# Spreading 1/rms through DRAM, spacing out the loads of phase 2, and moving its transposes

## What was changed

For tiles 1 to 7, 1/rms is written to DRAM (`r_scr`, four values a partition) and read back broadcast to all partitions into `rbc`; the diagonals, their matmuls, the bank and ScalarE's copy are gone. Token rows go to partitions as `(p h)` so that the read-back is in token order; the statistics of tiles 2 to 7 start one step earlier. `w_out` and `w_pg` are loaded in four pieces each in steps 67 to 74, the other loads of phase 2 move among and behind them. In phase 2 the transposes of a tile and ScalarE's copy of them move from behind the gate of the tile before to between its two halves.

```diff
 def stats_step(t):
-    return 8 * (t - 1) - 2
+    return 8 * (t - 1) - 3
...
-SPREAD = {4: 1}
+SPREAD = {3: 1}
...
+                def spread_rstd(j):
+                    e.wait_ge(p_rs, 2 * j)
+                    e.dma_start(out=r_scr[j], in_=stat1[:, 1, j, :]).then_inc(d_rw, 16)
+                    e.wait_ge(d_rw, 16 * j)
+                    e.wait_ge(v_h, 8 * j)
+                    e.dma_start(out=rbc[:], in_=r_scr[j].rearrange("p h -> (p h)").partition_broadcast(128)).then_inc(d_rb, 16)
...
                     if q == NQ + GLAG:
                         filled1(e, "ga", NQ - 1)
                         e.wait_ge(d_scrw, 48)
-                        e.dma_start(out=w_out[:], in_=scr_wout).then_inc(d_wout, 16)
                         for b in range(2):
                             e.wait_ge(d_m[b], 16 * 4)
                         load_m(0)
-                        load_x(0)
-                    if q == NQ + GLAG + 1:
-                        load_x(1)
-                        e.dma_start(out=w_pg[:], in_=scr_wpg).then_inc(d_wpg, 16)
-                    if q == NQ + GLAG + 2:
+                    if NQ + GLAG <= q < NQ + GLAG + 4:
+                        k = 2 * (q - NQ - GLAG)
+                        e.dma_start(out=w_out[:, k:k + 2], in_=scr_wout[:, k:k + 2]).then_inc(d_wout, 16)
+                    if q in (NQ + GLAG + 1, NQ + GLAG + 2):
+                        load_x(q - NQ - GLAG - 1)
+                    if q == NQ + GLAG + 3:
                         filled1(e, "i", NQ - 1)
                         e.dma_start(out=g2b[:], in_=g2_d.partition_broadcast(128)).then_inc(d_g2b, 16)
-                        e.dma_start(out=w_pe[:], in_=scr_wpe).then_inc(d_wpe, 16)
-                    if q == NQ + GLAG + 3:
-                        e.wait_ge(a_ss, 4 * NT - 4)
-                        e.dma_start(out=fg[:], in_=fg_d.partition_broadcast(128)).then_inc(d_fg, 16)
+                    if NQ + GLAG + 4 <= q < NQ + GLAG + 8:
+                        k = 2 * (q - NQ - GLAG - 4)
+                        e.dma_start(out=w_pg[:, k:k + 2], in_=scr_wpg[:, k:k + 2]).then_inc(d_wpg, 16)
+                    if q == NQ + GLAG + 6:
                         e.wait_ge(v_h, 8 * NT)
                         load_x(2)
+                    if q == NQ + GLAG + 8:
+                        e.dma_start(out=w_pe[:], in_=scr_wpe).then_inc(d_wpe, 16)
+                        e.wait_ge(a_ss, 4 * NT - 4)
                         load_x(3)
+                        e.dma_start(out=fg[:], in_=fg_d.partition_broadcast(128)).then_inc(d_fg, 16)
...
-                def spread_rstd(j):
-                    bank, full = claim1(e, "rb", j)
-                    e.wait_ge(p_dg, 4 * j)
-                    for h in range(4):
-                        ins = e.matmul(bank[:, h * 128:(h + 1) * 128], lhsT=ones[:], rhs=dgr[:, h, :], start=True, stop=True)
-                    ins.then_inc(full, 1)
...
                         for h in range(2):
+                            if h == 1 and t <= NU:
+                                turn(t - 1)
                             bank, full = claim2(e, "g%d" % h, i)
...
-                    if 1 <= t <= NU:
-                        i = t - 1
-                        e.wait_ge(v_n2, i + 1)
-                        if i >= 2:
-                            e.wait_ge(a_t2, i - 1)
-                        for k in range(8):
-                            ins = e.transpose(tp[i % 2][:, k, :], x1n[i % 3][:, k * 128:(k + 1) * 128], ident[:])
-                        ins.then_inc(pe_t2, 1)
+                    if t == 1:
+                        turn(0)
...
-                    if i == 0:
-                        e.wait_ge(a_rb, j + 1)
+                    if i == 0 and j == 0:
+                        e.wait_ge(a_rb, 1)
+                    elif i == 0:
+                        e.wait_ge(d_rb, 16 * j)
```

More of the change, by code:

```diff
@@ L56, in ring1 @@
         names = []
-        if q in SPREAD:
-            names.append(("rb", SPREAD[q]))
         if q < NQ:
@@ L107, in build_program @@
     fg_d = dt("final_g", [D], F32, kind="ExternalInput").ap()
+    r_scr = dt("r_scr", [NT, 128, 4], F32).ap()
     m_scr = dt("m_scr", [NT, 8, 128, T], BF16).ap()
@@ L144, in build_program @@
             rbc = sb1("rbc", [128, T], F32)
-            dgr = sb1("dgr", [128, 4, 128], F32)
             pw = sb1("pw_sb", [128, 4, 128], BF16)
@@ L209, in build_program @@
         a_s0, v_s0, a_ln = sem("a_s0"), sem("v_s0"), sem("a_ln")
-        a_ss, p_rs, p_dg, a_rb, v_h = sem("a_ss"), sem("p_rs"), sem("p_dg"), sem("a_rb"), sem("v_h")
+        a_ss, p_rs, d_rw, d_rb, a_rb, v_h = [sem(n) for n in "a_ss p_rs d_rw d_rb a_rb v_h".split()]
         p_xs, a_xs, a_c3, p_ha, v_cv, a_xcb = [sem(n) for n in "p_xs a_xs a_c3 p_ha v_cv a_xcb".split()]
@@ L234, in build_program @@
             emptied1["pp", q] = v_mb, q + 1
-        for j in range(NT):
-            emptied1["rb", j] = a_rb, j + 1
+        emptied1["rb", 0] = a_rb, 1
         for g in range(NQ // 2):
@@ L293, in load_xin @@
                 def load_xin(i):
-                    seq, r0 = rows2(i)
+                    seq, r0 = rows2(i // 4 * 4)
+                    src = x_d[seq, r0:r0 + T, :].rearrange("(p h) d -> h p d", h=4)[i % 4]
                     if i < 8:
-                        e.dma_start(out=rows[i - 4][:], in_=x_d[seq, r0:r0 + U, :]).then_inc(d_row[i - 4], 16)
+                        e.dma_start(out=rows[i - 4][:], in_=src).then_inc(d_row[i - 4], 16)
                         return
@@ L302, in load_xin @@
                         e.wait_ge(a_ss, i - 4)
-                    e.dma_start(out=xin[:], in_=x_d[seq, r0:r0 + U, :]).then_inc(d_xin, 16)
+                    e.dma_start(out=xin[:], in_=src).then_inc(d_xin, 16)
                 def load_xT(j, i):
@@ L371, in _ @@
                             load_xin(i + 1)
+                    if q in SPREAD:
+                        spread_rstd(SPREAD[q])
                     if j >= 1 and j + 1 < NT:
@@ L449, in rstd @@
                     e.tensor_tensor(out=dst, in0=dst, in1=col(MH).broadcast_to([128, n]), op=ALU.pow).then_inc(p_sem, 1)
[L451 to L456, removed]
-                    for h in range(4):
-                        e.tensor_scalar(out=dgr[:, h, :], in0=identf[:], scalar1=stat1[:, 1, j, h:h + 1], scalar2=None,
-                                        op0=ALU.mult).then_inc(p_dg, 1)
                 def halo_in(q):
@@ L505, in _ @@
                     if q in RSTD:
-                        rstd_diag(RSTD[q])
+                        t = RSTD[q]
+                        rstd(stat1[:, 0, t, :], stat1[:, 1, t, :], a_ss, 4 * t, p_rs, t - 1, 4)
                     if q < NQ:
@@ L600, in _ @@
                     p, r, n, g = q - GLAG, q - RLAG, q - MLAG, q // 2
-                    if q in SPREAD:
-                        spread_rstd(SPREAD[q])
                     if q < NQ:
@@ L651, in _, with turn @@
                         project("pp", n, w_p[n % 3][:, 8:12], yb[jm % 2], 4)
-                emptied_by_phase1(e, 6)
-                emptied_by_phase1(e, 7)
+                def turn(i):
+                    e.wait_ge(v_n2, i + 1)
+                    if i < 2:
+                        emptied_by_phase1(e, 6 + i)
+                    else:
+                        e.wait_ge(a_t2, i - 1)
+                    for k in range(8):
+                        ins = e.transpose(tp[i % 2][:, k, :], x1n[i % 3][:, k * 128:(k + 1) * 128], ident[:])
+                    ins.then_inc(pe_t2, 1)
                 for t in range(NU + 2):
@@ L657, in _ @@
                         if t == 0:
-                            e.wait_ge(d_wout, 16)
+                            e.wait_ge(d_wout, 64)
                         if t % 2 == 0:
@@ L670, in _ @@
                         if i == 0:
-                            e.wait_ge(d_wpg, 16)
+                            e.wait_ge(d_wpg, 64)
                             e.wait_ge(d_wpe, 16)
                         for h in range(2):
+                            if h == 1 and t <= NU:
+                                turn(t - 1)
                             bank, full = claim2(e, "g%d" % h, i)
@@ L708, in square @@
                                  accum_out=stat1[:, 0, i // 4, i % 4:i % 4 + 1]).then_inc(a_ss, 1)
[L710 to L714, removed]
                 e.dma_start(out=cst[:, 0:NCST], in_=cst_d).then_inc(d_cst, 16)
@@ L741, in _ @@
                             e.activation(out=be[i % 3], in_=be[i % 3], func=AF.Sqrt, scale=-1.0, bias=1.0).then_inc(a_sq, 1)
-                    if q in SPREAD:
-                        spread(SPREAD[q])
                     if q < NQ:
@@ L802, in _, with keep_turned @@
                         e.activation(out=xcb[q % 2][:], in_=bx[q % 4], func=AF.Copy).then_inc(a_xcb, 1)
+                def keep_turned(i):
+                    e.wait_ge(pe_t2, i + 1)
+                    if i >= 3:
+                        u = use2["g1", i - 3]
```

(6 more changed lines are left out.)

## What the kernel has to compute

```python
h = rmsnorm(x, norm_g)                        # x: (16, 2048, 1024) f32
z = h @ w_in                                  # 1024 -> 5120
xa, ga, xb, gb, ma, mb = jnp.split(z, split_points, axis=-1)
ya = rg_lru(causal_depthwise_conv(xa)) * silu(ga)
yb = multiscale_pool(xb) * silu(gb)
x = x + (sigmoid(ma) * (ya @ w_proj_lru) + sigmoid(mb) * (yb @ w_proj_pool)) @ w_out
x = x + sigmoid(rmsnorm(x) @ w_ple_gate) * (p @ w_ple_proj)
return rmsnorm(x)
```

## The kernel as it stood

| | before |
|---|---|
| time, median (lowest) | 1120.34 us (1118.95) |
| profiled execution, time and span | 1118.41 us, 1116.9 us |
| TensorE busy | 1045.0 us, 94% |
| VectorE busy | 867.5 us, 78% |
| ScalarE busy | 714.8 us, 64% |
| GpSimd busy | 418.8 us, 38% |
| chain that ended last | PE 63%, DVE 10%, issue 8%, DMA 6%, ACT 6%, POOL 4% |

### Profiler output for the unedited kernel

The page is one execution under the profiler, slowest core; times in us unless marked ns, Lnnn a source line. Parts: engine busy times, 40 slices in busy tenths (PEclk is TensorE's granted clock), DMA queues, the critical chain, the costliest instruction groups (busy, mean ns, idle before and its releaser), DMA issues.

```text
span 1116.9 us, 19292 instructions; the slowest of 8 cores (1109.1 to 1116.9 us)
## 1 busy us (share of the span) xinstructions
PE 1045.0 (94%) x4954; PEld 479.3 (43%) x4954; DVE 867.5 (78%) x1171; ACT 714.8 (64%) x1133; POOL 418.8 (38%) x642
## 2 busy tenths in 40 slices
PE   2777799999999999999999999999989999999994
PEld 0333344444444444444444444444434444444442
DVE  4598898788888979978987996887235777777775
ACT  2888777777777777776787677774114455555553
POOL 5555535344333543433344342341002333333331
PEclk9988899999999999999999999999989999999998
DMA  8999254374537322241241211111943555555542
GB/s 167 215 186 191 87 123 121 112 96 132 151 58 154 117 89 76 76 133 58 77 133 38 76 58 38 58 39 57 274 151 105 162 160 178 167 156 173 180 139 79
DMA packets 70332, 135.12 MB, mean 121 GB/s; under 512 B 6080, under 2 KB 34880, under 8 KB 69824
## 3 DMA queue, kind: packets, MB, share of 16 engines
q1 hardware_dynamic: 58256, 112.74, 32.0%
q0 software_dynamic: 11824, 21.11, 13.3%
q10 hardware_dynamic: 144, 0.04, 0.0%
HBM read 126.65 MB, written 33.03 MB: 143 GB/s over the span
## 4 chain that ended last, share of the span: by engine, by line
PE 63%; DVE 10%; issue 8%; DMA 6%; ACT 6%; POOL 4%; SPq 1%; DVEq 0%; ACTq 0%; POOLq 0%
PE ps L582 56%; DVE th L1000 3%; DVE xr L991 3%; ACT junk L832 3%; PE qs L664 2%; PE ps L619 2%; DMA xT<-xT 2%; DVE xr L1003 2%; POOL stat L446 2%; PE qs L678 2%; POOL stat L449 2%; DMA w_p<-scr_wp 1%; DMA be<-xT 1%; DMA xin<-x 1%; SPq L343 1%
## 5 line engine op out<-in xcount | busy, mean ns | idle before, releaser
L582 PE MATMUL ps<-hT,w_f_sb 128*128 128x512 bf16 x1536 | 364.6, 388 | 3.7 <-DVE hT L850 3.1
L582 PEld LDWEIGHTS ps<-hT,w_f_sb 128*128 128x128 bf16 x1536 | 153.1, 100 | 195.5 <-issue 24.1
L582 PE MATMUL ps<-hT,w_m_sb 128*128 128x512 bf16 x1024 | 231.9, 379 | 1.8 <-DVE sgb L914 1.8
L889 DVE SCALAR_TENSOR_TENSOR bx<-xs,cst,bx 128x512 f32<-128x512 f32 x192 | 176.4, 919 | 34.4 <-ACT bx L753 33.2
L582 PEld LDWEIGHTS ps<-hT,w_m_sb 128*128 128x128 bf16 x1024 | 100.3, 98 | 123.3 <-issue 3.1
L534 POOL TENSOR_SCALAR be<-be 128x512 f32<-128x512 f32 x64 | 76.9, 1202 | 185.0 <-ACT be L777 182.0
L582 PE MATMUL ps<-ya,w_p 128*128 128x512 bf16 x512 | 122.6, 383 | 3.6 <-DMA w_p<-scr_wp 3.6
L678 PE MATMUL qs<-w_pg_sb,x1nT 128*128 128x512 bf16 x512 | 120.9, 379 | 2.6 <-ACT x1nT L820 2.6
L664 PE MATMUL qs<-w_out_sb,mI 128*128 128x512 bf16 x512 | 115.5, 379 | 1.7 <-DVE thb L898 1.4
L895 DVE SCALAR_TENSOR_TENSOR tha<-tha,ps 128x512 f32<-128x512 f32 x64 | 43.7, 683 | 93.0 <-PE ps L582 93.0
L749 ACT ACTIVATE xs<-ps 128x512 f32<-128x512 f32 x64 | 38.0, 594 | 102.9 <-PE ps L582 102.9
(11 more groups left out here) (108 smaller groups left out, 1693.3 us busy)
## 6 DMA issues: line engine op xcount, KB each, us to landing
w_p<-scr_wp SPq DMA_DIRECT2D x56, 384.0 KB, 3.3
xr<-x SPq DMA_DIRECT2D x32, 512.0 KB, 3.8
y<-xr SPq DMA_DIRECT2D x32, 512.0 KB, 2.7
xT<-xT SPq DMA_DIRECT2D x56, 256.0 KB, 5.3
xin<-x SPq DMA_DIRECT2D x24, 512.0 KB, 4.3
m_scr<-mT SPq DMA_DIRECT2D x64, 128.0 KB, 1.7
mI<-m_scr SPq DMA_DIRECT2D x16, 512.0 KB, 5.4
w_f_sb<-w_in POOLq DMA_DIRECT2D x12, 512.0 KB, 31.0
```

The lines of the kernel that those rows point to most:

```text
L582: ins = e.matmul(bank[:], lhsT=w[:, k, :], rhs=src[:, k, :], start=(k == 0), stop=(k == nk - 1))
L889: e.scalar_tensor_tensor(out=bx[q % 4], in0=xs[:, tap:tap + T], scalar=col(CW + tap * 8 + s), in1=bx[q % 4], op0=ALU.mult, op1=ALU.add).th ...
```

## On the chip

New time over old: 1.0053, so slower.

The changed kernel took 1125.66 us (median), the kernel before 1120.19 us; the ratio is 1.0053, 95% interval 1.0042 to 1.0065. It is slower by 5.5 us, where 11 us faster had been forecast.

A forecast was written before the change was run, and what follows sets the result against it. TensorE was taken as the bound from about 100 us on, a ScalarE and VectorE chain before that. 7 + 5.4 + 1.2 - 2 = 11.6 us off 1120.3 gave 1109 us, range 1101 to 1117.

The forecast's parts named there:

- tile 1's round trip: Opening, write and read-back of 1/rms through DRAM: first tile left out of the sum, its TensorE work being hidden there.
- the strongest way to the other side: Tile 1's turn, opening: write and read-back take 17 us, VectorE stands; with the late mI the kernel ends near 1123.
- the late mI: Start of phase 2: 1.5 MB queued ahead of the second mI load, already late by 0.2 us; charged 2 us.
- The gains: Matmuls spreading 1/rms and their waits, 7 us off, plus the w_p delay at phase 2's weight burst, 5.4 us off.
- The steady state: Phase 1's later tiles: the DRAM round trip has about a step of slack and should cost nothing.
- the spreading matmuls and the waits for their diagonals: Phase 1, TensorE: seven tiles' matmuls 6.2 us and two waits for GpSimd 4.0 us; 7 of 10.2 us counted.
- the late `w_p`: Phase 2's weights, queued in one burst, delay w_p; spreading them over eight steps saves 5.4 us of TensorE wait and slow matmuls.
- The transposes: Phase 2: they only change place; the steady period is set by TensorE and stays.
- the gain at the tail: End of phase 2: two waits for x1nT, 2.6 us; the first becomes a wait for x1n, so 1.2 us off.

## Looking back

### Why the prediction was wrong

**The main cause, outright.** The change was slower because tile 1's 1/rms makes its round trip through DRAM while the opening's weights and x tiles fill the DMA engines. The 2 KB write took 23.4 us to land, 1.8 us behind a 512 KB load (`xin`) that SyncE had issued before it, and the read-back 9.9 us. VectorE stood 17.6 us for it (13.1 to 17.6 over the cores), and its other work of the step, on which ScalarE and through it TensorE depend, stood behind it in order. With tile 1 alone put back to TensorE the kernel took 1115.6 us against 1125.7: 10 us. The second cause is the second tile of the merged result (`mI`), at the start of phase 2: with 1.5 MB queued ahead of it, it landed some 11 us after its issue, where these loads took 5.3 in the median before. With those loads moved earlier and nothing else changed the kernel took 1118.4 us: 7 us. With both it took 1106.5 us, 13.7 under the 1120.2 of the kernel before (its ratio to the runs taken beside it is 0.9855, interval 0.9787 to 0.9923).

**The step that failed: tile 1's round trip was put at nothing.** The prediction's sum left the first tile out, as lying in a stretch where TensorE is not the limit, so that it would neither gain nor cost. But what paces the opening is the chain through ScalarE and VectorE, as the prediction itself says, and the round trip was put on exactly that chain; it cost 10 us. Step 6 began at 87.5 us on core 0 where it had begun at 76.4; the 11 us shrank to 6 by step 14, and the rest of phase 1's gain covered that and no more: phase 2 began at 831.2 us, before at 832.0.

The prediction had named this stall as the strongest way to the other side, with an end near 1123. That the end came close is in part luck. It put the round trip at 17 us, twice the 8.8 us in which `xin` landed; but that was the median of five loads issued from 25 to 130 us, and the one of the opening had taken 30.9 us in the same trace (30.8 to 35.1 over the cores):

```profile
xin<-x SPq DMA_DIRECT2D x1, 512.0 KB, 30.9
```

The trip measured 33.4 us, from the write's issue at 50.8 to the landing of the read at 84.2, and VectorE was free for tile 1's norm at 66.8. By an estimate from these times a trip of 17 us would have ended at 67.8 and held VectorE up by 1 us only. So the right reading was the landing time in the opening itself, where the DMA engines of the kernel before were full from 30 to 100 us (a share of 1.04 to 1.07 in the profile).

**Under-sized: the late mI.** The prediction charged 2 us for the 1.5 MB that now stand in the queue ahead of the second `mI` load; the mechanism and the sign were right. Measured are a wait of 2.7 to 6.2 us, then sixteen matmuls in 4.98 to 6.3 us in place of 3.62, and 6.8 us on phase 2 as a whole. The 2 us came without a working. They left no room for the other loads of x and p that shared the engines (the DMA share was 0.93 to 1.0, at 239 to 289 GB/s), nor for the slow matmuls: after TensorE had stood 5 us its granted clock was 0.50.

**Right in sum: the gains.** The waits for `w_p`, the projection weights that came late behind the burst, are gone (3.6 us on the core profiled before), and the matmuls behind them run at their usual 1.89 us for eight. The steady state is as forecast: tiles 2 to 7 make the round trip in 3.9 + 3.2 us, and VectorE waits for it in none of them. The gains were put at 7 us for the spreading matmuls and the waits for their diagonals, and 5.4 for the late `w_p`. With both costs undone phase 2 began at 820.3 us in place of 832.1 (means of cores 0 to 5), so these 12.4 us measured 11.8. How they split is not shown, since neither was run by itself; the wait for `w_p` was 0 to 4.2 us over the cores before, 2.0 in the mean, so 5.4 is likely too much for most of them.

**The transposes: the period right, the gain at the tail not there.** The steady period of phase 2 is 8.22 us in both traces (from one tile's `w_out` matmuls to the next). For the end of phase 2 the prediction counted 1.2 us off, one of two waits for the turned tile (x1nT). Two waits of 1.3 to 1.5 us did become one of 2.2 to 2.4, now for x1n. But from the last tile's `w_out` matmuls to the end of the span it was 32.8 to 33.1 us over the cores and is 32.1 to 33.9 (means 33.0 and 33.3). On six of the eight cores the eight matmuls behind the longer wait took 3.1 to 3.5 us in place of 1.89; on core 0 the granted clock from 1093 to 1096 us was 0.56. Before (core 2), then after (core 0):

```profile
1093.69 1.89 PE L678 MATMUL qs<-w_pg_sb,x1nT 128*128 128x512 bf16 x8 [1.32 <-ACT x1nT L820]
...
1093.35 1.01 PE L653 MATMUL tp<-ident,x1n 128*128 128x128 bf16 x8 [2.44 <-DVE x1n L1005]
1094.15 3.19 PE L682 MATMUL qs<-w_pg_sb,x1nT 128*128 128x512 bf16 x8
```

**Another queue does not help.** With the two DMAs of tile 1 issued from ScalarE's empty queue the write still took 10.5 to 13.7 us, the read 9.4 to 10.6, and VectorE waited 13.1 to 15.2. The Trainium skill says in "DMA: Bandwidth & Descriptors", section "Issuing engines are not separate DMA queues", that DMAs of any issuing engine run on the same 16 DMA engines and interleave; these rows agree with it. That the write landed sooner than the 17.9 to 23.4 us of SyncE's queue would fit a line on one's own queue that comes on top, but it also left 6 to 9 us later, and no run tells the two apart.

### What to carry to other kernels

A DMA round trip that replaces a little compute has no single price: look up the landing times in the very stretch where it will run, and behind what it will queue. Where one tile of many lies in a loaded stretch, treat it apart (here: keep tile 1 on TensorE and move tiles 2 to 7), because on an engine that works in order one late tile stops everything behind it. When loads are spread to unblock one transfer, list which later transfer now stands behind them, and order the queue by the time at which each load is needed.

### What was not expected of the hardware

A write of 2 KB took 23.4 us behind a queue of large loads, and 10.5 to 13.7 us alone on its queue while other queues streamed; in the quiet part of the same kernel it took 3.9 us. After a wait of 5.1 us TensorE's next sixteen matmuls took 4.98 us at a granted clock of 0.50 in place of 3.62, so this wait cost about a quarter more than its length; on another core a wait of 2.75 us was followed by sixteen in 6.30 us, and cost nearly twice its length. At the end of phase 2 one wait of 2.2 to 2.4 us in place of two of 1.3 to 1.5 gained nothing in the mean over the cores, since on six of eight the matmuls behind it ran slow.
